# First projection over eight PSUM banks with the heads finished one by one, and a query projection in one pass over k

## What was changed

The first projection takes all four heads of a k-tile together, in eight banks: heads 0 and 1 in the four side banks, heads 2 and 3 in the four job banks. That holds for k-tiles 0 to 4. The last three k-tiles are taken head by head, so head 0 is complete first. The second pass for head 3 is gone, and slots are released during the first pass. The sums of squares are issued after the k-tile 5 of head 1, when ScalarE has copied head 0 out of its banks; head 0 is scaled by `R` from that copy. Heads 2 and 3 get buffers of their own. The query chunks go over k once, both halves of a bank within a k-tile. `kd_turn(2)`, `kd_turn(3)`, the diagonals, the levels and the state of the first four heads are issued later on TensorE, the last level and the state within the next stage `f1`. ScalarE and VectorE split units 4 to 7 sooner, and do the small lower-bound work, value copies and query steps at other places. The number of matmuls in each stage is the same.

```diff
--- before.py
+++ after.py
@@ -52,10 +52,11 @@
 WARM = 14
+HEAD_MAJOR = 5
-STAGES = (("f0", 1, 6, 4), ("q", 2, 2, 4), ("v0", 1, 8, 4), ("f1", 1, 8, 4), ("v1", 1, 8, 4), ("mq", 1, 2, 4),
+STAGES = (("f0", 1, 4, 4), ("q", 2, 2, 4), ("v0", 1, 8, 4), ("f1", 1, 8, 4), ("v1", 1, 8, 4), ("mq", 1, 2, 4),
...
-        FE = [at("FE0", A1 + 4, [P, SEQ]), at("FE1", A1 + 8, [P, SEQ])]
+        FE0, FE1 = at("FE0", A1 + 4, [P, SEQ]), at("FE1", A1 + 8, [P, SEQ])
+        FE = [FE0, FE1, at("FE2", A2 + 24, [P, SEQ]), at("FE3", A2 + 28, [P, SEQ]), FE0, FE1, FE0, FE1]
...
         def f_job(h, half):
 
-            return JOB[f"f{h // 4}"] + (2 * (h % 4) if h != 3 else 4) + half
+            return JOB[f"f{h // 4}"] + 2 * (h - 2 if h < 4 else h % 4) + half
 
         def f_full(eng, h, half):
-            if h == 2:
-                side_full(eng, ("f2", half))
+            if h < 2:
+                eng.wait_ge(s_head, 2 * h + half + 1)
             else:
                 job_full(eng, f_job(h, half))
 
         def f_bank(h, half):
-            return side(("f2", half)) if h == 2 else bank(f_job(h, half))
+            return side(("f", h, half)) if h < 2 else bank(f_job(h, half))
 
         def f_read(ins, h, half):
-            if h == 2:
-                side_read(ins, ("f2", half))
+            if h < 2:
+                side_read(ins, ("f", h, half))
             else:
                 job_read(ins, f_job(h, half))
 
         def f_taken(eng, h):
             for half in range(2):
-                if h == 2:
-                    side_taken(eng, ("f2", half))
+                if h < 2:
+                    side_taken(eng, ("f", h, half))
                 else:
                     job_taken(eng, f_job(h, half))
...
 
@@ -379,7 +382,7 @@
 
         def side_full(eng, name):
 
-            eng.wait_ge(s_side, side_use[name] + 1)
+            eng.wait_ge(s_side, side_use[name] + 1 - BANKS)
 
         def side_read(ins, name):
 
@@ -480,7 +483,7 @@
                 pe.wait_ge(s_set, 2)
                 pe.wait_ge(s_xacc, 4)
                 for half in range(2):
-                    mm(side(("ss", half)), ones[:, :], SQ[:, 1, 0, half * HALF:(half + 1) * HALF], start=True, stop=True)\
+                    mm(begin(("ss", half)), ones[:, :], SQ[:, 1, 0, half * HALF:(half + 1) * HALF], start=True, stop=True)\
                         .then_inc(s_side, 1)
 
             def rt_turn(half):
@@ -493,61 +496,80 @@
             for _ in range(WARM):
                 mm(Z[:, 0, 0:P], ones[:, :], ones[:, :], start=True, stop=True)
 
-            for name in (("ss", 0), ("ss", 1), ("f2", 0), ("f2", 1)):
+            for name in (("f", 0, 0), ("f", 0, 1), ("f", 1, 0), ("f", 1, 1)):
                 begin(name)
-            w0 = [(w_hi[0][:, 0, h * P:(h + 1) * P], w_lo[0][:, 0, h * P:(h + 1) * P]) for h in range(3)]
+            w0 = [(w_hi[0][:, 0, h * P:(h + 1) * P], w_lo[0][:, 0, h * P:(h + 1) * P]) for h in range(4)]
             pe.wait_ge(s_w_hi_half, 1)
             for half, high, low in ((0, s_xhi_half, s_xlo_half), (1, s_xhi, s_xlo)):
                 pe.wait_ge(high, 1)
-                for h in range(3):
+                for h in range(4):
                     mm(f_bank(h, half), w0[h][0], xhi[half][:, 0, :], start=True, stop=False)
                 pe.wait_ge(low, 1)
-                for h in range(3):
+                for h in range(4):
                     mm(f_bank(h, half), w0[h][0], xlo[half][:, 0, :], start=False, stop=False)
                 pe.wait_ge(s_w_lo_half, 1)
-                for h in range(3):
+                for h in range(4):
                     mm(f_bank(h, half), w0[h][1], xhi[half][:, 0, :], start=False, stop=False)
-            for k in range(1, KB):
+
+            def head_part(h, k):
+
                 u = UNIT["f0"] + k // 2
-                split(pe, u)
+                wh, wl = w_hi[slot(u)][:, k % 2, h * P:(h + 1) * P], w_lo[slot(u)][:, k % 2, h * P:(h + 1) * P]
+                for half in range(2):
+                    mm(f_bank(h, half), wh, xhi[half][:, k, :], start=False, stop=False)
+                    mm(f_bank(h, half), wh, xlo[half][:, k, :], start=False, stop=False)
+                    ins = mm(f_bank(h, half), wl, xhi[half][:, k, :], start=False, stop=(k == KB - 1))
+                    if k == KB - 1:
+                        ins.then_inc(s_head if h < 2 else s_job, 1)
+                return ins
+
+            for k in range(1, HEAD_MAJOR):
+                split(pe, UNIT["f0"] + k // 2)
                 pe.wait_ge(s_xlo, k + 1)
-                if k == KB - 2:
-                    sums()
-                for h in range(3):
-                    wh, wl = w_hi[slot(u)][:, k % 2, h * P:(h + 1) * P], w_lo[slot(u)][:, k % 2, h * P:(h + 1) * P]
-                    for half in range(2):
-                        mm(f_bank(h, half), wh, xhi[half][:, k, :], start=False, stop=False)
-                        mm(f_bank(h, half), wh, xlo[half][:, k, :], start=False, stop=False)
-                        ins = mm(f_bank(h, half), wl, xhi[half][:, k, :], start=False, stop=(k == KB - 1))
-                        if k == KB - 1:
-                            ins.then_inc(s_side if h == 2 else s_job, 1)
-            head_job(f_job(3, 0), UNIT["f0"], 3 * P, last=True, between={2: [rt_turn(0)], 4: [rt_turn(1)]})
+                for h in range(4):
+                    ins = head_part(h, k)
+                if k % 2:
+                    release(UNIT["f0"] + k // 2, ins)
+            for h in range(4):
+                for k in range(HEAD_MAJOR, KB):
+                    if h == 0:
+                        split(pe, UNIT["f0"] + k // 2)
+                        pe.wait_ge(s_xlo, k + 1)
+                    ins = head_part(h, k)
+                    if (h, k) == (1, 5):
+                        sums()
+                    if (h, k) == (3, 5):
+                        release(UNIT["f0"] + 2, ins)
+                        rt_turn(0)()
+                    if (h, k) == (3, 6):
+                        rt_turn(1)()
+            unit_freed[UNIT["f0"] + 3] = (s_job, JOB["f0"] + 4)
 
             def q_job(ch, between):
 
                 for i in range(2):
                     job_taken(pe, JOB["q"] + 2 * ch + i - BANKS)
-                for part in range(2):
-                    for k in range(KB):
-                        u = UNIT["q"] + 4 * ch + k // 2
-                        split(pe, u)
-                        xh, xl = xhi[1][:, k, 2 * P:], xlo[1][:, k, 2 * P:]
-                        for i in range(2):
-                            j = JOB["q"] + 2 * ch + i
+                for k in range(KB):
+                    u = UNIT["q"] + 4 * ch + k // 2
+                    split(pe, u)
+                    xh, xl = xhi[1][:, k, 2 * P:], xlo[1][:, k, 2 * P:]
+                    for i in range(2):
+                        j = JOB["q"] + 2 * ch + i
+                        for part in range(2):
                             out = bank(j)[:, part * 2 * P:(part + 1) * 2 * P]
                             c = (2 * i + part) * P
                             wh, wl = w_hi[slot(u)][:, k % 2, c:c + P], w_lo[slot(u)][:, k % 2, c:c + P]
-                            mm(out, wh, xh, start=(k == 0), stop=False)
+                            mm(out, wh, xh, start=(k == 0 and part == 0), stop=False)
                             mm(out, wh, xl, start=False, stop=False)
-                            ins = mm(out, wl, xh, start=False, stop=(k == KB - 1))
-                            if part and k == KB - 1:
-                                ins.then_inc(s_job, 1)
-                        if part and k == KB - 1:
-                            unit_freed[u] = (s_job, JOB["q"] + 2 * ch + 2)
-                        elif part and k % 2:
-                            release(u, ins)
-                        for work in between.get(KB * part + k, ()):
-                            work()
+                            ins = mm(out, wl, xh, start=False, stop=(k == KB - 1 and part == 1))
+                        if k == KB - 1:
+                            ins.then_inc(s_job, 1)
+                    if k == KB - 1:
+                        unit_freed[u] = (s_job, JOB["q"] + 2 * ch + 2)
+                    elif k % 2:
+                        release(u, ins)
+                    for work in between.get(k, ()):
+                        work()
 
-            q_job(0, {4: [kd_turn(0)]})
-            q_job(1, {0: [kd_turn(1)], 13: [kd_turn(2)]})
+            q_job(0, {3: [kd_turn(0)]})
+            q_job(1, {1: [kd_turn(1)]})
             for b in range(2):
                 f, v = f"f{b}", f"v{b}"
                 for i in range(4 * b):
-                    between = ({1: [turned_values(0)], 2: [mix(0, 0)], 5: [mix(0, 1)]}, {}, {2: [kd_turn(4)]}, {3: [kd_turn(5)]})[i]
+                    between = ({0: [level(0, 7)], 1: [state(0)], 3: [turned_values(0)], 4: [mix(0, 0)], 6: [mix(0, 1)]}, {},
+                               {2: [kd_turn(4)]}, {3: [kd_turn(5)]})[i]
```

(95 more changed lines are left out.)

## The program it belongs to

```python
xn = rms_norm(h, pre_norm_g[layer])
z = jnp.einsum('bsd,de->bse', xn, a_w_in[layer])
q_pre, f_pre, i_in, g_main, mq, g_mem = split_cols(z, A_IN_SPLITS)
o_main = hgrn2_mixer(q_pre, f_pre, i_in, lb_all[layer], a_out_norm_g[layer])
o_main = o_main * jax.nn.silu(g_main)
o_mem = memory_attention(mq, mem_n, w_mem_kv[layer]) * jax.nn.silu(g_mem)
y = jnp.einsum('bse,ed->bsd', jnp.concatenate([o_main, o_mem], axis=-1), a_w_out[layer])
h = h + rms_norm(y, post_norm_g[layer])

# hgrn2_mixer: decay f and key k from f_pre, query from q_pre, per head and token
log_f = jnp.logaddexp(jnp.log(lbf), jnp.log1p(-lbf) + jax.nn.log_sigmoid(fp))
k = (1.0 - lbf) * jax.nn.sigmoid(-fp)
q = jax.nn.silu(q_pre)
# S_t = diag(f_t) S_{t-1} + (1 - f_t) i_t^T ;  o_t = S_t^T q_t
```

## Where the time went without the edit

| | |
|---|---|
| time, median of 2 runs | 510.87 us (501.73 to 520.02) |
| profiled execution | 501.46 us; span of its slowest core 499.6 us |
| spans of the 8 cores | 492.6 to 499.6 us, granted clock 0.987 to 1.000 |
| busy: PE / PEld | 480.6 us (96%) / 403.1 us (81%) |
| busy: DVE / ACT / POOL | 335.8 us (67%) / 299.6 us (60%) / 56.9 us (11%) |
| chain that ended last | PE 79%, DVE 7%, DMA 5%, ACT 4%, issue 2% |
| loaded | 65.69 MB, mean 133 GB/s |

### Profiler output for the unedited kernel

One profiled execution on the slowest core, in us unless ns is written; L12 is line 12 of the kernel. 1 busy time (PEld: TensorE's weight loads), 2 busy tenths in 40 slices (PEclk: granted clock), 3 DMA queues, 4 the chain that ended last, 5 costly groups with the idle time before them and its releaser, 6 DMA issues.

```text
span 499.6 us, 6636 instructions; the slowest of 8 cores (492.6 to 499.6 us)
## 1 busy us (share of the span) xinstructions
PE 480.6 (96%) x2480; PEld 403.1 (81%) x2480; DVE 335.8 (67%) x540; ACT 299.6 (60%) x470; POOL 56.9 (11%) x39
## 2 busy tenths in 40 slices
PE   6898997999899999999999999999999999999995
PEld 6686897888788888888898888888877777778884
DVE  1496698835855265687635455578755998787895
ACT  3583768626454345554444595784556967659773
POOL 0000000052850000047920000000000000000000
PEclk8899998999999999999999999999999999999998
DMA  6960332400040002200146655644529768736481
GB/s 191 267 186 0 106 123 111 169 0 1 0 157 14 0 0 81 89 1 0 43 128 190 231 167 172 235 145 164 173 84 286 249 228 245 256 127 212 129 328 49
DMA packets 21362, 66.64 MB, mean 133 GB/s; under 512 B 4051, under 2 KB 4435, under 8 KB 20947
## 3 DMA queue, kind: packets, MB, share of 16 engines
q1 hardware_dynamic: 21187, 66.22, 40.7%
q10 hardware_dynamic: 144, 0.01, 0.0%
HBM read 65.69 MB, written 0.52 MB: 133 GB/s over the span
## 4 chain that ended last, share of the span: by engine, by line
PE 79%; DVE 7%; DMA 5%; ACT 4%; issue 2%; SPq 2%; POOL 1%; DVEq 0%; ACTq 0%
PE Z L437 15%; PE Z L439 14%; PE Z L438 14%; DMA w_raw<-in_a_in 4%; PE S L415 4%; PE Z L460 4%; PE Z L458 4%; PE Z L459 4%; DVE w_lo L1336 2%; PE S L575 2%; PE S L595 2%; PE S L734 1%; PE S L750 1%; DVE SQ L1353 1%; PE Z L540 1%
## 5 line engine op out<-in xcount | busy, mean ns | idle before, releaser
L1336 DVE TENSOR_TENSOR w_lo<-w_raw,w_hi 128x1024 fp32r<-128x1024 f32 x107 | 127.9, 1230 | 40.5 <-ACT w_hi L870 40.4
L870 ACT ACTIVATE w_hi<-w_raw 128x1024 fp32r<-128x1024 f32 x107 | 109.2, 1055 | 33.9 <-DMA w_raw<-in_a_in 14.6
L437 PE MATMUL Z<-w_hi,XS 128*128 128x512 f32 x192 | 78.5, 409 | 0.0
L439 PE MATMUL Z<-w_hi,XS 128*128 128x512 f32 x192 | 75.0, 391 | 0.0
L438 PE MATMUL Z<-w_lo,XS 128*128 128x512 f32 x192 | 74.9, 390 | 0.0
L1955 POOL TENSOR_TENSOR E<-E,T 128x512 f32<-128x512 f32 x14 | 24.6, 1758 | 193.3 <-ACT E L984 192.9
L439 PEld LDWEIGHTS Z<-w_hi,XS 128*128 128x128 f32 x192 | 36.0, 188 | 7.7
L438 PEld LDWEIGHTS Z<-w_lo,XS 128*128 128x128 f32 x192 | 36.2, 188 | 6.5 <-issue 0.2
L437 PEld LDWEIGHTS Z<-w_hi,XS 128*128 128x128 f32 x192 | 36.2, 189 | 6.5 <-issue 0.2
L458 PE MATMUL Z<-XS,w_hi 128*128 128x512 f32 x80 | 32.2, 402 | 0.0
L460 PE MATMUL Z<-XS,w_lo 128*128 128x512 f32 x80 | 31.2, 390 | 0.0
(11 more groups left out here) (301 smaller groups left out, 1052.5 us busy)
## 6 DMA issues: line engine op xcount, KB each, us to landing
w_raw<-in_a_in SPq DMA_DIRECT2D x39, 512.0 KB, 4.0
w_raw<-in_b_in SPq DMA_DIRECT2D x24, 512.0 KB, 5.0
w_raw<-in_mem_kv SPq DMA_DIRECT2D x16, 512.0 KB, 4.7
w_raw<-in_a_out SPq DMA_DIRECT2D x12, 512.0 KB, 3.3
w_raw<-in_b_out SPq DMA_DIRECT2D x12, 512.0 KB, 5.5
x_raw<-in_x SPq DMA_DIRECT2D x7, 512.0 KB, 15.3
w_raw<-in_kv SPq DMA_DIRECT2D x4, 512.0 KB, 4.5
MT<-in_memt SPq DMA_DIRECT2D x1, 1024.0 KB, 4.9
```

The costliest lines, as they stand in the source:

```text
L437: mm(bank(j), hi(k), wh, start=(n == 0), stop=False)
L439: ins = mm(bank(j), lo(k), wh, start=False, stop=end)
L870: A(w_hi[slot(u)][:, :, :], w_raw[slot(u)][:, :, :], ACT.Copy).then_inc(s_w_hi, 1)
L1336: TT(w_lo[slot(u)][:, :, :], w_raw[slot(u)][:, :, :], w_hi[slot(u)][:, :, :].bitcast(F32), ALU.subtract)\
```

## On the chip

New time over old: 0.9917, so faster.

The changed kernel takes 498.62 us (median of 16 runs), the kernel before 501.73 us (median of 15). The ratio is 0.9917, with a 95% interval of 0.9888 to 0.9945: 0.83% less, or 4.2 us of 501.73 (2.8 to 5.6 us). The ratio compares the fast runs alone, while the medians, and the 510.87 us of the first two runs (one of them 520.02 us), have slow ones among them, so that the medians lie 3.1 us apart and not 4.2.

The account below looks back on a forecast made before the run. TensorE, busy for 96% of the span, was taken as the bound, so only waits could go: 3.6 us in the first projection and about 2 us in the query chunks, 5.6 us off 501.5, giving 496 us, range 489 to 503.

Parts of the forecast that it names:

- its two waits: First projection: TensorE's waits before the sums of squares (2.3 us) and for a weight's low part (1.3 us) go, 3.6 us.
- the 2.7 us of waits: Query chunks: TensorE's waits for low parts, 2.7 us; half of these plus the 1.7 us clock dip counted, about 2 us.
- the 1.7 us of low clock: Granted clock dips to 0.83 at 80 to 90 us, worth 1.7 us; half of 2.7 + 1.7 counted, about 2 us.
- The doubt about VectorE being full: VectorE busy 9.86 of 10 us at 30 to 40, 9.80 at 80 to 90 us; so only half of 2.7 + 1.7 counted.
- nothing behind takes the gain back: Stages behind the query chunks: the 5.6 us stays gained, since TensorE stays the bound.
- The level's 1.4 us: TensorE's wait for a level: counted as 0, as the chain on VectorE and ScalarE is as long as before.
- The rival with the row norm: Later row norm shifts the decay chain some 6 us; TensorE waits in the value stage: 506 us; chance of slower 0.05.
- The low clock at the start: Granted clock of 0.72 at 8 to 20 us: it stays.

## Afterwards

### Why the forecast of 496 us held, and which of its steps did not

The change made the kernel 0.83% faster by the ratio of runs side by side (0.55 to 1.12%), 4.2 us; the medians are 501.73 and 498.62 us. The forecast was 5.6 us, to 496 us, with a range of 489 to 503 us. This range holds the time of before as well, so it says little that it was met.

The main cause is the first projection: with all four heads in each k-tile TensorE has work while input still arrives, and it waits less for low parts and ahead of the sums of squares. With the single pass over the queries and the later places undone, so that this part stays with the earlier splits of the weight units, the kernel took 496.19 us, a ratio of 0.9866 (0.9793 to 0.9940) to before. The other two parts add nothing to that together: with both the ratio is 0.9917. The later places of diagonals, levels and state cost 0.7 to 0.9%, and the single pass gains 0.2 to 0.4%, which the intervals do not resolve.

**The first projection: right in direction, and the waits only in part.** The forecast took its two waits as gone, 2.3 us for the sum of squares and 1.3 us for a low part, 3.6 us. Counted from the first matmul, as the mean of 8 cores, the query chunks start at 47.95 us and not at 52.15 us: 4.2 us. Waits make up 2.9 us of this, 3.4 us before and 0.5 us after. The wait ahead of the sums did not go on every core: at that place TensorE now waits for ScalarE's copy of head 0, 2.2 us on one core, 1.1 on another, 0.3 or nothing on six. (With this part alone it was 4.4 us on one core.) The other 1.3 us is mostly matmuls that started further apart, at the lower clock: some of it right behind the wait for the sums, where two cores show 0.83 and 0.92 at 40 to 50 us before and none below 1.00 after, and most of the rest in the first 20 us, where the clock differs from core to core. So the sum of this stage came out by a term that the forecast did not have. Nor is 4.2 us exact: in four more kernels with the same first projection the query chunks start at 48.12 to 49.08 us.

The later place of the sums does not carry the gain by itself. With the sums moved alone, in the old kernel, the ratio to before was 1.0112, because the second pass waited 6.8 us for the banks of head 0, which are scaled by the row norm that needs the sums. What head 3 in the common pass, the copy of head 0 and the earlier splits bring each was not measured apart.

**The query chunks: right mechanism, too small.** The forecast took half of the 2.7 us of waits and of the 1.7 us of low clock, 2 us. The stage shrank by 3.2 us, 27.56 to 24.34 us, of which 0.6 us is a turn of keys that moved out to the next stage. The other 2.6 us are mostly the waits for low parts, 2.0 us as the mean of the cores before, which went altogether; the 2.7 us were those of the slowest core, and the dip behind them was on that core alone. The doubt about VectorE being full did not bear: the single pass needs the units at an even pace, and units 4 to 7 are split sooner. The runs ask for both. With the queries back in two passes waits of 0.9 to 2.9 us came back and the value projection started 3.6 us later, 1.0 us of it from the stage ahead. With the single pass alone, in the old kernel, a wait of 1.3 us for a low part turned up at the value projection, and of a lead of 2.1 us 0.2 us was left by the end of the next stage. The timed runs of that kernel still show 0.5% (0.9925 to 0.9977), so how much the single pass is worth alone is not settled.

**The later levels: wrong.** The forecast gave them no price, and held that nothing behind takes the gain back, since TensorE stays the bound. Between the start of the value projection and the end of the stage behind it TensorE lost 2.2 us of its lead of 7.4 us, 0.6 us of it to the turn of keys that had moved there. The later positions were a cost: with diagonals, turned keys, levels and state put back to their old places the kernel took 494.11 us, ratio 0.9825 (0.9753 to 0.9897), against 0.9917 with them late, and the two stages took 109.73 us, not 112.81 us. The reason is a loop through other engines. VectorE and ScalarE wait for TensorE's diagonals and turned keys, 4.83 and 7.84 us, where they had waited 0.75 and 3.72 us with the old places; held up there, ScalarE reaches two levels late; behind these stand, in its order, the copies that empty the value banks; and TensorE waits 2.0 us for such a bank. On half of the cores the granted clock then fell, to between 0.83 and 0.89 over the 10 us around it: on the slowest core matmuls that had started 0.23 us apart started 0.42 us apart. With the two copies put ahead of the two levels, and all else as changed, the wait went and the kernel took 493.74 us, ratio 0.9814 (0.9770 to 0.9857). The two stages took 109.73 us there as well, so in these stages the later places cost nothing but this wait and the low clock behind it.

The value block was complete before TensorE's first level product at 110.15 us, but its copy on ScalarE started at 123.20 us, right behind the level that ScalarE had waited 3.62 us for. The Trainium skill, in "PSUM — Partial Sum Buffer", section "Engine vs sequencer instructions", says: "ScalarE/VectorE/GpSimdE queues are strict FIFO." This case's trace agrees with it for ScalarE.

**The level's 1.4 us: counted as 0, and it went.** The forecast let TensorE's wait of 1.4 us for a level product stand, as the chain behind it was as long as before. All eight cores have it before and none after. It went with the new first projection, the earlier splits and the other new places of small work on ScalarE and VectorE, which were not told apart, and not with TensorE's later places: with the places undone, in both kernels that had them back at the old ones, it is gone too, and with the single pass alone, in the old kernel, it stayed. Why the chain then comes in time was not followed further.

**The rival with the row norm: did not happen.** It feared a decay chain 6 us later. The norm did come 4.2 us later, ready at 48.8 us and not at 44.6 us on the slowest cores, but the first exponential of the chain starts at 49.69 us, against 49.54 us: before, it had waited for head 0 to be scaled, now head 0 is there and waits for the norm.

**The low clock at the start: neither shown to stay nor to go.** The forecast said that the 0.72 at 8 to 20 us stays. The stretch shows 0.72 to 1.00 on different cores both before and after, and which cores are low changes from one kernel's execution to the next, so the runs do not tell.

That the sum came near the measured gain is partly luck, as errors balanced: leaving the moved turn aside, some 0.6 us too little in each of the first two stages, and 1.7 us lost in the next two and 0.3 us behind them that had been counted as nothing.

### What to carry to other kernels

Giving the input-bound stage more work per tile pays by the waits it fills, and a second pass over the same weights is a good place to take that work from: here this part, with the weights split sooner, gave a ratio of 0.9866. A piece issued later on the fullest engine is not free even if its operands look early (here 0.7 to 0.9%): ask who waits for its result, and what stands behind that waiter in its queue. After a gain upstream, look at the copies that free the banks: here two of them, put ahead of two other instructions of ScalarE, were worth 1.0%. And when a forecast is a sum of waits, take them as the mean of the cores as well as from the slowest: the waits for low parts in the query chunks were 2.7 us on the slowest and 2.0 us as the mean.

### What the runs showed of the hardware

A wait of 2.0 us of TensorE in a busy stretch was followed on half of the cores by a stretch at a lower granted clock, and on the others by none. On the slowest core of the changed kernel (timeline of PE; start us, us, what, idle before and its releaser):

```profile
124.55 0.47 PE L440 MATMUL Z<-w_hi,XS 128*128 128x512 f32 x1 [2.00 <-ACT VP L1005]
124.86 0.39 PE L441 MATMUL Z<-w_lo,XS 128*128 128x512 f32 x1
125.08 0.39 PE L442 MATMUL Z<-w_hi,XS 128*128 128x512 f32 x1
125.31 0.59 PE L440 MATMUL Z<-w_hi,XS 128*128 128x512 f32 x1
125.70 0.63 PE L441 MATMUL Z<-w_lo,XS 128*128 128x512 f32 x1
126.12 0.63 PE L442 MATMUL Z<-w_hi,XS 128*128 128x512 f32 x1
126.55 1.91 PE L597 MATMUL S<-E 128*128 128x128 f32 x8
```

The eight small matmuls of a level (L597) take 1.91 us there, and 1.05 us at full clock, and the slowing ends by 128.7 us, so TensorE ran at the lower of its levels, 1.2 GHz, for some 3.4 us. In the window of 122 to 132 us four of the eight cores (2, 5, 6 and 7) show 0.83 to 0.89, and cores 0, 1, 3 and 4 with the same wait show 1.00. In the kernel with the queries in two passes, where all eight cores wait 2.0 us at the same place, the fall came on three (1, 5 and 7), so it is not bound to a core. From the start of the value projection to the end of `f1` the four that slowed took 113.5 to 113.7 us and the other four 111.9 to 112.2 us. So the price of the same wait of 2.0 us is some 1.6 us higher on the cores whose clock fell, and the time is that of the slowest core.
